# Reader-less TensorE products at the head of the seven-product stages and ahead of the gated product's first column sums

## The chip, the cores and the metric

The kernel runs on one core of a Trainium2 chip. The metric is the device time of one execution in microseconds (us), median over several runs. All data is float32. In the trace each float32 product shows as two TensorE records ("x8" is four products); a record's own duration includes pipeline latency, so the cost of a product in a stream is read from start to start.

## The reference, cut to what matters

The reference is a two-block model on 1024 tokens of width 1024. Block one has three mixers side by side, whose outputs are concatenated and projected, and then a gated addition; block two has two layers, each with a mixer, its output projection, and an expert layer:

```python
mix = jnp.concatenate([y_rg, y_gdn, y_s5], axis=-1)          # width 2048
h = h + mix @ w_out[i]                                        # "wout"
gate = jax.nn.sigmoid(rms_norm(h, ple_norm_g[i]) @ ple_w_gate[i])
h = h + gate * (p[i] @ ple_w_proj[i])                         # "ple"
...
# layer 0 of block two: y_x = concat([a_x, b_x]) @ w_out      # "abo"
# layer 1 of block two: (u * v) @ gm_w_out, width 2048        # "gmo0", "gmo1"
x = x + gt1 * yx
```

The factors `gt1` and the other adaLN columns come from `silu(cond) @ w_mod + b_mod`, one matrix-vector product of 1024 by 6144 for each layer.

## The kernel before, in words

The program is a chain of stages. Each stage has one block with an instruction stream for each engine, and ends with a barrier over all engines (line 78); so the first instruction of a stage on any engine can't start before the last work of the stage ahead.

**Seven-product stages.** `stage_seven` (line 2150) computes `H += LT.T @ W` for 1024 by 1024 outputs by a scheme with seven block products instead of eight: the table `SEVEN` lists for each product the sum of blocks of the left side, the sum of blocks of the right side, and where the result is added. VectorE makes the sums of blocks, chunk by chunk (`sa`, line 2345, and `sb_`, line 2353), TensorE multiplies (line 2301 for the first six products, line 2313 for the seventh), VectorE adds the PSUM banks to H (line 2364). Within a product the chunk index k runs outside, and four token tiles t run inside, each with its own PSUM bank. The first product needs the first block sum of VectorE for its left side; its right side is a block of weights that was loaded earlier (`first.w`). Where the output has a gain row, VectorE also scales each weight chunk first (line 2340). In this code `stage_seven` is called four times: "wout" and "abo" once, "gmo" twice (lines 4600, 4625, 4644).

**The gated product.** `stage_gemm` (line 2029) is called once, as "ple". Its TensorE stream makes 16 units u of (column half, token tile): eight chunk products with `ple_w_gate` into one bank, two chunk products with `ple_w_proj` into another (line 2086). ScalarE takes the sigmoid (line 2099), VectorE multiplies and adds (lines 2116 and 2117). Beside this, `ModColumns` computes the adaLN columns: the weights of `w_mod` are streamed in by the SP queue (line 1965), VectorE accumulates them per partition, weighted with the condition (lines 1979 and 1985; 16 operations for each of the units 0 to 3, 8 for each later one, issued in `side` after each unit's own work), and TensorE turns the sums into columns: `md.turn`, called after unit u for group u - 2, waits until VectorE has finished that group (`s_used`) and issues 4 or 8 products with a moving operand of one column into bank 7 (line 1997). "Turn 0" below is the one after unit 2.

**Products without a reader.** `keep_clock` (line 91, the products on line 95) issues a number of 128 by 128 by 512 products of the identity with itself into a bank that nobody reads before it is overwritten. The kernel before has nine calls of it, one of them at the head of `stage_gemm` (line 2073).

Of the kernel before, what the change touches and what calls it, by code (L numbers as in the profile page):

```python
# [90 lines left out]
def keep_clock(eng, C, bank, count):  # L91

    moving = C.ident[:, :].unsqueeze(1).to_broadcast([P, BANK // P, P])
    for _ in range(count):
        eng.matmul(C.ps[bank][:, :].rearrange("p (a b) -> p a b", a=BANK // P), C.ident[:, :], moving, start=True, stop=True)  # L95
# [1933 lines left out]
def stage_gemm(nc, C, A, name, srcs, H, mode, gain_row=None, turned=None, extra=None):  # L2029

    NC_ = D // BANK
    ns = len(srcs)
    with Stage(nc, name) as st:
        ws = [st.sb(f"w{i}", [P, 2, K, BANK]) for i, (_, _, K) in enumerate(srcs)]
        tmp = st.sb("tmp", [P, 2, BANK])
        s_w = [[[st.sem(f"w{i}_{c}_{j}") for j in range(len(rows))] for c in range(NC_)] for i, (_, rows, _) in enumerate(srcs)]  # L2040
        s_mm = [st.sem(f"mm{i}") for i in range(ns)]
        gain = st.sb("gain", [P, D]) if gain_row is not None else None
        s_t = st.sem("turnedrows")
        s_sg, s_v, s_ev, s_g = st.sem("sig"), st.sem("dve"), st.sem("evac"), st.sem("gain")
        md = ModColumns(st, C, A, *extra) if extra else None
        nq = 3 if md else 4
        block = st.block()

        @block.sync
        def _(eng):  # L2050
            for c in range(NC_):
                for i, (_, rows, K) in enumerate(srcs):
                    nb = ws[i].shape[1]
                    if c >= nb:
                        eng.wait_ge(s_mm[i], NT * (c - nb + 1))
                    for j, (ps, ks, W) in enumerate(rows):
                        eng.dma_start(ws[i][ps, c % nb, ks, :], W[:, :, c * BANK:(c + 1) * BANK]).then_inc(s_w[i][c][j], 16)
                if turned and c == 0:
                    eng.dma_start(turned[0][:, :, :], turned[1].rearrange("(k p) s -> p k s", p=P)).then_inc(s_t, 16)
            if gain is not None:  # L2060
                eng.dma_start(gain[:, :], gain_row.partition_broadcast(P)).then_inc(s_g, 16)
            if md:
                md.loads(eng)
                md.store(eng)

        @block.gpsimd
        def _(eng):
            if md:
                md.norm_gains(eng)

        @block.tensor
        def _(eng):
            keep_clock(eng, C, 0, 4)
            for c in range(NC_):
                for t in range(NT):
                    u = c * NT + t
                    for i, (LT, rows, K) in enumerate(srcs):
                        if u >= nq:
                            eng.wait_ge(s_ev, u + 1 - nq)
                        if turned and u == 0 and i == ns - 1:  # L2080
                            eng.wait_ge(s_t, 16)
                        for k in range(K):
                            for j, (_, ks, _) in enumerate(rows):
                                if t == 0 and k == ks.start:
                                    eng.wait_ge(s_w[i][c][j], 16)
                            ins = eng.matmul(C.ps[(u % nq) * ns + i][:, :], LT[:, k, t * P:(t + 1) * P],  # L2086
                                             ws[i][:, c % ws[i].shape[1], k, :], start=(k == 0), stop=(k == K - 1))
                        ins.then_inc(s_mm[i], 1)
                    if md and 2 <= u < SHARE + 2:
                        md.turn(eng, u - 2)  # L2090

        @block.scalar
        def _(eng):
            if mode == "gate":
                for u in range(NC_ * NT):
                    eng.wait_ge(s_mm[0], u + 1)
                    if u >= 2:
                        eng.wait_ge(s_ev, u - 1)
                    eng.activation(tmp[:, u % 2, :], C.ps[(u % nq) * ns][:, :], ACT.Sigmoid).then_inc(s_sg, 1)

        @block.vector
        def _(eng):
            step = Steps(eng, s_v)
            side = md.sums(eng) if md else iter(())
            if gain is not None:
                eng.wait_ge(s_g, 16)
            for c in range(NC_):
                for t in range(NT):
                    u = c * NT + t
                    h = H[:, t, c * BANK:(c + 1) * BANK]  # L2110
                    eng.wait_ge(s_mm[ns - 1], u + 1)
                    ps = C.ps[(u % nq) * ns + ns - 1][:, :]
                    tm = tmp[:, u % 2, :]
                    if mode == "gate":
                        eng.wait_ge(s_sg, u + 1)
                        step(eng.tensor_tensor(tm, tm, ps, ALU.mult))
                        eng.tensor_tensor(h, h, tm, ALU.add).then_inc(s_ev, 1)
                    elif gain is not None:
                        if u >= 2:
                            eng.wait_ge(s_ev, u - 1)  # L2120
                        step(eng.tensor_tensor(tm, ps, gain[:, c * BANK:(c + 1) * BANK], ALU.mult))
                        eng.tensor_tensor(h, h, tm, ALU.add).then_inc(s_ev, 1)
                    else:
                        eng.tensor_tensor(h, h, ps, ALU.add).then_inc(s_ev, 1)
                    if md and u < SHARE + 2:
                        for _ in range(16 if u < 4 else 8):
                            next(side, None)
                    if md and u == SHARE + 2:
                        md.finish(eng)
# [20 lines left out]
def stage_seven(nc, C, A, name, LT, rows, K, H, first, gained=False, room=None, extra=None, norm=None, after=None):  # L2150

    K2, TH, NP = K // 2, NT // 2, len(SEVEN)
    with Stage(nc, name) as st:
# [6 lines left out]
        md = ModColumns(st, C, A, *extra, wt[:, 0:first.NK, 0:BANK].rearrange("p (s k) c -> p s k c", k=KQ)) if extra else None  # L2160
# [99 lines left out]
        def _(eng):  # L2260
# [11 lines left out]
            def operands(p, k):  # L2272
                a, b, _ = SEVEN[p]
                if len(a) > 1:
                    eng.wait_ge(s_a, K2 * na[p] + k + 1)
                    left = sa[:, k, :]
                else:
                    th, kh, _ = a[0]
                    left = LT[:, kh * K2 + k, half(th)]
                if len(b) > 1:  # L2280
                    eng.wait_ge(s_b, K2 * nb[p] + k + 1)
                    right = sb_[:, k, :]
                else:
                    kh, c, _ = b[0]
                    ready(eng, kh, c, k)
                    right = weight(kh, c, k)
                return left, right

            def free(p, t):
                q, t0 = divmod(TH * p + t - nbk, TH)  # L2290
                if q >= 0:
                    eng.wait_ge(s_acc, nacc[q] + (t0 + 1) * len(SEVEN[q][2]))

            for p in range(NP):
                if p + 1 < NP:
                    for k in range(K2):
                        left, right = operands(p, k)
                        for t in range(TH):
                            if k == 0:
                                free(p, t)  # L2300
                            ins = eng.matmul(bank(p, t), left[:, t * P:(t + 1) * P], right, start=(k == 0), stop=(k == K2 - 1))
                            if k == K2 - 1:
                                ins.then_inc(s_mm, 1)
                        if k < K2 - 1:
                            ins.then_inc(s_ch, 1)
                        if md and (p, k) in TURNS:
                            md.turn(eng, TURNS[p, k])
                else:
                    for t in range(TH):
                        free(p, t)  # L2310
                        for k in range(K2):
                            left, right = operands(p, k)
                            ins = eng.matmul(bank(p, t), left[:, t * P:(t + 1) * P], right, start=(k == 0), stop=(k == K2 - 1))  # L2313
                        ins.then_inc(s_mm, 1)
                        if md and t == 0:
                            md.turn(eng, SHARE - 1)
                        if norm:
                            turn(t)
# [2407 lines left out]
```

## Time and profile before

| | us |
|---|---|
| median of 3 runs | 4503.54 |
| lowest and highest run | 4497.92, 4506.18 |
| the profiled execution's own time | 4503.68 |
| its span from the first to the last instruction | 4501.7 |
| mean granted TensorE clock (1 = full) | 0.969 |

The profile is of one execution. TensorE is busy for 4191.2 us of the span (93%), VectorE for 62%, ScalarE 23%, GpSimd 15%. TensorE's clock has two levels, 1.2 and 2.4 GHz; the profile gives the granted share, 0.50 or 1.00, for any stretch. In the timeline a line gives start, length, engine, source line, what was written from what, the number of records, and in brackets how long the engine was idle before and what released it.

### The profile page before, as it was taken

To read this page: it belongs to the slowest core of one execution; us is meant where nothing else is said; L and a number is where in the kernel's file an instruction comes from. 1 tells how busy PE (TensorE), PEld (TensorE's weight loads), DVE (VectorE), ACT (ScalarE), POOL (GpSimd) and SP (SyncE) were. 2 spreads that over 40 slices of the span, in tenths; PEclk is the share of its full clock that TensorE was granted. 3 is DMA by queue.
4 is the path that set the end of the run, shared out by engine and by line. 5 is a ranking of instruction groups with operands and counts; after the bars stand their busy time and mean duration, and the time that the engine had idled before them with its cause. 6 is when DMAs were issued, how large, how long until landed. Compare 5 with 4: busy or idle time off the path is not lost. (4 is left out here: it accounts for less than half of the span.)

```text
span 4501.7 us, 42704 instructions
## 1 busy us (share of the span) xinstructions
PE 4191.2 (93%) x15104; PEld 2019.6 (45%) x15104; DVE 2796.4 (62%) x4383; ACT 1054.7 (23%) x2003; POOL 659.8 (15%) x499
## 2 busy tenths in 40 slices
PE   8999999997899999887889999989999998999996
PEld 3444444694444454446533333334454543333332
DVE  3555564544677416665767777755656566778775
ACT  3334553255010211273121111113210112111111
POOL 1010110200000001293102222210000000222221
PEclk9999999998999999998999999999999999999998
DMA  5122224546527311107149999962011115999995
GB/s 116 46 66 70 66 68 147 166 135 237 151 89 248 92 54 58 56 1 214 50 149 335 338 344 328 331 225 89 0 62 63 52 38 209 334 327 331 339 344 207
DMA packets 495135, 739.96 MB, mean 164 GB/s; under 512 B 131094, under 2 KB 237430, under 8 KB 494968
## 3 DMA queue, kind: packets, MB, share of 16 engines
q1 hardware_dynamic: 471752, 694.28, 44.6%
q0 software_dynamic: 10016, 36.18, 3.1%
q10 hardware_dynamic: 13200, 7.34, 0.6%
q8 instruction: 96, 1.57, 0.1%
q14 instruction: 71, 0.58, 0.0%
HBM read 660.65 MB, written 77.06 MB: 164 GB/s over the span
## 5 line engine op out<-in xcount | busy, mean ns | idle before, releaser
L514 PE MATMUL ps<-hT,pr_w 128*128 128x512 f32 x1344 | 590.7, 597 | 5.1 <-issue 3.8
L514 PEld LDWEIGHTS ps<-hT,pr_w 128*128 128x128 f32 x1344 | 255.2, 192 | 321.2 <-issue 318.3
L2754 PE MATMUL ps<-X,moe_hT 128*128 128x512 f32 x512 | 222.4, 592 | 0.0
L2754 PE MATMUL ps<-moe_wd,moe_hT 128*128 128x512 f32 x512 | 222.4, 592 | 0.0
L95 PE MATMUL ps<-ident 128*128 128x512 f32 x318 | 155.3, 649 | 29.9 <-PEq L78 29.9
L2861 DVE TENSOR_TENSOR ffn_w12g<-ffn_w12g,ffn_w11g 128x1024 f32<-128x1024 f32 x64 | 78.2, 1222 | 156.0 <-DMA ffn_w11u<-in_moe_w_up 156.0
L2754 PEld LDWEIGHTS ps<-moe_wd,moe_hT 128*128 128x128 f32 x512 | 96.0, 190 | 114.8 <-issue 114.8
L2754 PEld LDWEIGHTS ps<-X,moe_hT 128*128 128x128 f32 x512 | 96.0, 190 | 114.8 <-issue 114.8
L2364 DVE TENSOR_TENSOR X<-X,ps 128x512 f32<-128x512 f32 x192 | 118.2, 682 | 33.7 <-PE ps L2313 32.5
L2693 POOL TENSOR_TENSOR moe_xg<-moe_xT 128x256 f32<-128x256 f32 x16 | 78.0, 4875 | 388.3 <-ACT moe_xT L2817 361.2
L4539 POOL TENSOR_SCALAR attn_Sc<-attn_Sc,attn_rd 128x640 f32<-128x640 f32 (+1 forms) x64 | 116.6, 1843 | 55.6 <-DVE attn_rd L4520 55.6
L2488 POOL MEMSET route_wr<- 128x256 f32 x2 | 0.6, 311 | 838.2 <-POOLq L78 838.2
L2735 PE MATMUL ps<-ffn_w22g,moe_xg 128*64 128x512 f32 x256 | 119.3, 600 | 3.8 <-POOL moe_xg L2698 2.1
L894 DVE TENSOR_SCALAR pr_cv<-pr_raw,pr_gw 128x1024 f32<-128x1024 f32 x24 | 20.0, 834 | 163.2 <-ACT pr_raw L680 163.1
L2735 PE MATMUL ps<-ffn_w22u,moe_xg 128*64 128x512 f32 x256 | 119.7, 601 | 0.0
L2086 PE MATMUL ps<-ple_w,mix 128*128 128x512 f32 x256 | 117.0, 611 | 0.0
L95 PEld LDWEIGHTS ps<-ident 128*128 128x128 f32 x318 | 65.6, 210 | 114.0 <-issue 113.9
L2735 PE MATMUL ps<-ffn_w21u,moe_xT 128*64 128x512 f32 x256 | 115.1, 592 | 0.0
L2735 PE MATMUL ps<-ffn_w11g,moe_xg 128*64 128x512 f32 x256 | 115.1, 592 | 0.0
L2735 PE MATMUL ps<-ffn_w12u,moe_xg 128*64 128x512 f32 x256 | 115.1, 592 | 0.0
L2735 PE MATMUL ps<-ffn_w12g,moe_xg 128*64 128x512 f32 x256 | 115.1, 592 | 0.0
L2735 PE MATMUL ps<-ffn_w21g,moe_xT 128*64 128x512 f32 x256 | 115.1, 592 | 0.0
(821 smaller groups left out, 8980.3 us busy)
## 6 DMA issues: line engine op xcount, KB each, us to landing
moe_wd<-in_moe_w_down SPq DMA_DIRECT2D x32, 2048.0 KB, 17.2
X<-in_moe_w_down SPq DMA_DIRECT2D x32, 2048.0 KB, 18.6
ffn_w12g<-in_moe_w_gate SPq DMA_DIRECT2D x32, 1024.0 KB, 8.4
ffn_w12u<-in_moe_w_up SPq DMA_DIRECT2D x32, 1024.0 KB, 11.9
ffn_w21g<-in_moe_w_gate SPq DMA_DIRECT2D x32, 1024.0 KB, 12.6
ffn_w21u<-in_moe_w_up SPq DMA_DIRECT2D x32, 1024.0 KB, 14.0
ffn_w11g<-in_moe_w_gate SPq DMA_DIRECT2D x60, 512.0 KB, 10.7
ffn_w11u<-in_moe_w_up SPq DMA_DIRECT2D x60, 512.0 KB, 12.3
```

The lines of the kernel that those rows point to most:

```text
L95: eng.matmul(C.ps[bank][:, :].rearrange("p (a b) -> p a b", a=BANK // P), C.ident[:, :], moving, start=True, stop=True)
L514: ins = eng.matmul(C.ps[r % NRING][:, :], w[:, (n // 2) % NW, k, (n % 2) * P:(n % 2 + 1) * P], HT[:, k, half * BANK:(half + 1) * BANK], st ...
L894: step(eng.tensor_scalar(out, r[:, 0:SEQ], wt[:, 0:1], None, ALU.mult))
L2086: ins = eng.matmul(C.ps[(u % nq) * ns + i][:, :], LT[:, k, t * P:(t + 1) * P], ws[i][:, c % ws[i].shape[1], k, :], start=(k == 0), stop=(k ...
L2364: eng.tensor_tensor(h, h, bank(p, t), ALU.add if sg > 0 else ALU.subtract).then_inc(s_acc, 1)
L2488: eng.memset(wr[:, :, :], 0.0).then_inc(s_z, 1)
L2693: eng.tensor_tensor(xs[:, 0, :, :], x21, x22, ALU.add).then_inc(s_S, 1)
L2735: ins = eng.matmul(C.ps[bank][TH * m:TH * (m + 1), :], left(x, q, k), rows(b, m, q, k), start=(k == 0), stop=(k == QK - 1), tile_position= ...
L2754: ins = eng.matmul(C.ps[6 + half][:, :], hT[:, QK * h + k, :], down(q, h)[:, k, half * BANK:(half + 1) * BANK], start=(h == 1 and k == 0), ...
L2861: eng.tensor_tensor(piece(out, m, q, c), piece(a, m, q, c), piece(b, m, q, c), ALU.subtract).then_inc(s_T, 1)
L4539: ins = eng.tensor_scalar(Sc[q][:, g, h, lo:], Sc[q][:, g, h, lo:], rd[q][:, i:i + 1], None, ALU.mult)
```

## The change

Two calls of `keep_clock` are added; nothing is removed or moved. Three products go into bank 0 at the head of TensorE's stream in every `stage_seven`, with no wait in front of them. Four products go into bank 7 in `stage_gemm`, behind unit 2's products and ahead of turn 0.

```diff
@@ -2086,6 +2086,8 @@
                             ins = eng.matmul(C.ps[(u % nq) * ns + i][:, :], LT[:, k, t * P:(t + 1) * P],
                                              ws[i][:, c % ws[i].shape[1], k, :], start=(k == 0), stop=(k == K - 1))
                         ins.then_inc(s_mm[i], 1)
+                    if md and u == 2:
+                        keep_clock(eng, C, 7, 4)
                     if md and 2 <= u < SHARE + 2:
                         md.turn(eng, u - 2)
 
@@ -2291,6 +2293,7 @@
                 if q >= 0:
                     eng.wait_ge(s_acc, nacc[q] + (t0 + 1) * len(SEVEN[q][2]))
 
+            keep_clock(eng, C, 0, 3)
             for p in range(NP):
                 if p + 1 < NP:
                     for k in range(K2):
```

The function that both call:

```python
def keep_clock(eng, C, bank, count):

    moving = C.ident[:, :].unsqueeze(1).to_broadcast([P, BANK // P, P])
    for _ in range(count):
        eng.matmul(C.ps[bank][:, :].rearrange("p (a b) -> p a b", a=BANK // P), C.ident[:, :], moving, start=True, stop=True)
```

## Rows read from the trace of the kernel before

**Rows 1.** The page, busy time of TensorE over the span.

```profile
PE 4191.2 (93%) x15104; PEld 2019.6 (45%) x15104; DVE 2796.4 (62%) x4383; ACT 1054.7 (23%) x2003; POOL 659.8 (15%) x499
```

**Rows 2.** Timeline of TensorE at the four heads, first 32 records, and 32 following.

```profile
1109.66 16.08 PE L2301 MATMUL ps<-wout_firstw,wout_sumA 128*128 128x512 f32 x32 [5.71 <-DVE wout_sumA L2345]
...
2174.02 16.38 PE L2301 MATMUL ps<-abo_firstw,abo_sumA 128*128 128x512 f32 x32 [3.65 <-DVE abo_sumA L2345]
2190.24 13.90 PE L2301 MATMUL ps<-abo_w,abo_sumA 128*128 128x512 f32 x32
2203.97 2.31 PE L2301 MATMUL ps<-abo_sumB,hA 128*128 128x512 f32 x5
...
3389.43 16.25 PE L2301 MATMUL ps<-gmo_firstw,gmo_sumA 128*128 128x512 f32 x32 [5.41 <-DVE gmo_sumA L2345]
...
3615.98 15.62 PE L2301 MATMUL ps<-gmo_firstw,gmo_sumA 128*128 128x512 f32 x32 [5.41 <-DVE gmo_sumA L2345]
```

**Rows 3.** Stretches: length, busy us (records) of five engines, TensorE's granted clock, DMA.

```profile
1108.92:1109.66 0.74, 0.00 (x0) 0.00 (x0) 0.74 (x2) 0.00 (x0) 0.00 (x0) 0.50 0.03 11
2172.60:2174.02 1.42, 0.00 (x1) 0.00 (x1) 1.35 (x3) 0.00 (x0) 0.00 (x0) 0.50 0.01 4
3388.01:3389.43 1.42, 0.00 (x1) 0.00 (x1) 1.35 (x3) 0.00 (x0) 0.00 (x0) 0.50 0.27 43
3614.55:3615.98 1.43, 0.00 (x0) 0.00 (x1) 1.35 (x3) 0.00 (x0) 0.00 (x0) 0.96 0.26 43
...
2174.02:2178.81 4.79, 4.79 (x6) 2.19 (x7) 3.55 (x6) 0.00 (x0) 0.00 (x0) 0.50 1.01 224
...
3615.98:3619.26 3.28, 3.28 (x4) 1.51 (x5) 3.28 (x6) 0.00 (x0) 0.00 (x0) 0.50 0.98 350
1353.12:1356.20 3.08, 3.08 (x4) 1.48 (x5) 0.00 (x0) 1.24 (x1) 0.00 (x0) 0.50 0.60 191
...
1384.66:1387.00 2.34, 0.00 (x1) 0.00 (x0) 2.31 (x4) 0.00 (x0) 0.00 (x0) 0.99 1.05 388
```

**Rows 4.** Timeline of the SP queue: first issue of "wout", "ple" and the second "gmo".

```profile
1108.87 12.05 SPq L2209 DMA_DIRECT2D wout_w<-in_w_out  x14
...
1353.07 1.91 SPq L2057 DMA_DIRECT2D ple_w<-in_ple_w_gate  x4
...
3614.50 3.11 SPq L2209 DMA_DIRECT2D vG<-in_gm_w_out  x6
```

**Rows 5.** Timeline of TensorE in "ple".

```profile
1353.12 5.22 PE L95 MATMUL ps<-ident 128*128 128x512 f32 x8 [2.16 <-PEq L78]
...
1390.03 3.57 PE L1997 MATMUL ps<-ones,ple_modacc 128*128 128x1 f32 x16 [5.37 <-DVE ple_modacc L1985]
1393.47 8.96 PE L2086 MATMUL ps<-ple_w,mix 128*128 128x512 f32 x16
...
1405.68 7.11 PE L2086 MATMUL ps<-ple_w,mix 128*128 128x512 f32 x16
...
1414.97 1.95 PE L1997 MATMUL ps<-ones,ple_modacc 128*128 128x1 f32 x16 [0.45 <-DVE ple_modacc L1985]
1416.78 8.81 PE L2086 MATMUL ps<-ple_w,mix 128*128 128x512 f32 x16
...
1427.43 1.95 PE L1997 MATMUL ps<-ones,ple_modacc 128*128 128x1 f32 x16
```

**Rows 6.** Timeline of VectorE in "ple".

```profile
1378.74 0.88 DVE L1979 TENSOR_SCALAR ple_modacc<-ple_modw,cond 128x512 f32<-128x512 f32 x2 [9.79 <-DMA ple_modw<-in_w_mod]
...
1417.07 10.31 DVE L1985 SCALAR_TENSOR_TENSOR ple_modacc<-ple_modw,cond,ple_modacc 128x512 f32<-128x512 f32 x14
...
1466.54 0.69 DVE L2116 TENSOR_TENSOR ple_tmp<-ple_tmp,ps 128x512 f32<-128x512 f32 x1 [1.95 <-PE ps L2086]
```

**Rows 7.** Timeline of VectorE in "wout", around the end of the first product.

```profile
1139.52 0.69 DVE L2345 TENSOR_TENSOR wout_sumA<-mix 128x512 f32<-128x512 f32 x1 [2.74 <-PE ps L2301]
```

## The prediction

> **What bounds the kernel now.** The page comes first: TensorE is busy for 93% of the span [rows 1], so whatever lengthens its stream where it is the bound lengthens the run. The change adds only TensorE work, 3 products at each of four heads and 4 in "ple", 16 in all. Next comes TensorE's timeline at the places touched, then the granted clock there, then the engine for which TensorE waits.
>
> At the heads TensorE stands idle for 3.65 to 5.71 us, released by VectorE's first block sum, and its first 32 records then take 16.08, 16.38, 16.25 and 15.62 us, where 32 records at full clock take 13.90 [rows 2]. The excess, 2.18, 2.48, 2.35 and 1.72 us, is half the time spent at half clock: the longest such stretch is 4.79 us and the shortest 3.28, both at 0.50 [rows 3]. So the head clock costs 8.73 us over the kernel, and that is all that can be had back there.
>
> How much of the idle time can the new products use? They stand behind the stage's barrier. In "ple", whose head already has such products, SP's first issue is at 1353.07 and TensorE's first product at 1353.12 [rows 4, 5]: TensorE is past the barrier 0.05 us after SP. By SP's issues the new products can start at about 1108.92 in "wout" and 3614.55 in the second "gmo" [rows 4], and likewise in the other two. The first real product starts 0.74, 1.42, 1.42 and 1.43 us later [rows 3]: that is the cover. The greater part of the idle time lies in the stage ahead, where the change puts nothing. The same rows give the clock just there: 0.50 at three heads and 0.96 at the fourth [rows 3]. At three heads the clock has fallen before the new products can begin.
>
> In "ple" the order of waits is another. Turn 0 comes after 5.37 us of idle time; it takes 3.57 us and the 16 records behind it 8.96, where such groups take 1.95 and 7.11 at full clock [rows 5]. The lost 1.62 + 1.85 = 3.47 us look like a gain to be had. But VectorE, which makes the sums that the turns read, runs without a pause from 1378.74, when the first weights land, until its first wait for TensorE, which ends at 1466.54 [rows 6].
>
> **The change part by part: the heads.** One record costs (2203.97 - 2190.24) / 32 = 0.429 us from start to start at full clock [rows 2]; three products are six records, 2.57 us at full clock and 5.15 at half. Let s be the start of the first real product now, c the cover, d the time at half clock counted from the first product, and W the work at full clock. Now the stream ends at s + W + d/2. After, it begins c earlier and has 2.57 us more work: s - c + 2.57 + W + d'/2, with d' counted from the first new product. If the clock needs as long to rise from its first product as now (d' = d), the shift is 2.57 - c: 1.83, 1.15, 1.15 and 1.14 us, in sum +5.27 us. The products raise the clock earlier, but by the cover only, and that is worth half the cover; the rest of them delays the real product.
>
> What stands for d' = d is that the four heads and the head of "ple" agree: with real products the clock rises 3.28 to 4.79 us after the first, and with the reader-less products of "ple" it is still at 0.50 for at least 3.08 us after the first [rows 3]. Those 8 records take 5.22 us where eight at full clock would take about 3.5, so the rise falls inside them [rows 5]. Reader-less products raise the clock as real ones do, and not faster.
>
> The bounds: if the clock never fell at the heads, d' = 0, and the sum loses 8.73: 5.27 - 8.73 = -3.46 us. If the rise counted only from the first real product, all three products would run at half clock and d would follow in full: 2.57 more at each head, 5.27 + 4 x 2.57 = +15.6 us. I take +5.27, nearest to the five stretches measured.
>
> The time of a rise varies between executions of equal code: the two "gmo" heads have the same 5.41 us of idle time before them, and lose 2.35 and 1.72 us [rows 2]. The Trainium skill, "TensorE: Matmul & The Clock Gate", Part 1, What's actually happening, says the number of products at the lower clock is run-variable and should not be fitted to a specific count; by it the sum would be no single number but anything between the bounds, and the two "gmo" heads agree.
>
> Does the shift reach the end? In "abo" and "gmo" the next records follow without a pause [rows 2], so the stream is the bound. In "wout", VectorE waits for TensorE near the end of the first product, 2.74 us [rows 7], and its later sums and adds, for which TensorE waits in turn, start from there; the shift passes through in full. The identity and bank 0 are free at the barrier, no DMA is issued, no queue is passed, and nobody waits for the new products but the stream behind them.
>
> **The change part by part: "ple".** Four products, 3.43 us, start at about 1384.5 at a clock of 0.99 [rows 3], and end at about 1387.9, before turn 0 can start at 1390.03: hidden under VectorE's sums. If VectorE finished its sums at once, they would cost the whole 3.43 us. Turn 0 and the unit behind it may then run at full clock, up to 3.47 us earlier. What is late next is VectorE: group 3 ends at 1417.07 + 10.31 = 1427.38, and turn 3 starts at 1427.43 [rows 5, 6]. VectorE has no wait for TensorE on the way there, so nothing moves that end; TensorE's earlier units become waits ahead of turns 1, 2 and 3, some 2 us each. Gain at turn 3: 0. Behind turn 3 TensorE is the bound (VectorE waits for it at 1466.54). The bounds: 3.47 gained, which the unbroken VectorE stream excludes, and a loss: ahead of turn 2, 0.45 us of idle time and 1.95 us of one-column products are followed by a unit of 8.81 instead of 7.11 us [rows 5]. A new wait ahead of turn 3 can bring the same 1.70 us behind it, where nothing absorbs it. I take 0, and keep +1.70 for the range.
>
> **Sum.** 4 heads +5.27, "ple" 0. The profiled execution took 4503.68 us, its span 4501.7 and 1.98 around it; with +5.27 that is 4508.95, say 4509.0. It is 0.14 us from the median of the runs shown, 4503.54, so the same figure holds against the median. One measurement of this kernel can tell about 0.2%, 9.0 us, from no change; +5.3 us is 0.12%, no measurable change.
>
> **The rivals.**
> *Faster: the gaps are filled.* The new products lie wholly in idle time, the clock stays up, and "ple" keeps its gain: -8.73 - 3.47 = -12.2 us, 4491.5. For it: the idle time of 5.4 to 5.7 us is longer than the 2.57 us of the products [rows 2]. Against it: only 0.74 to 1.43 us of it lies behind the barrier, with the clock at half already at three heads [rows 3]. Chance 0.04. The Trainium skill, same page, Why this matters for your kernels, advises against gaps between bursts of products; by that rule this is the outcome. The rows agree that the clock falls in the gap, but the change fills only its end.
> *No net cost at the heads.* The rise comes so much earlier that the lower clock is mostly avoided: 0 to -3.46 us, about 4502. For it: at the second "gmo" the clock is still at 0.96 ahead of the products. Chance 0.10.
> *Slower: the reader-less products are paid at half clock.* The place is the four heads, the price 5.15 - c each, +15.6 us, 4519.3. It decides for slower once the half-clock time of at least two heads does not shorten for the work that is added. For it: three heads begin at 0.50. Against: the products at the head of "ple". Chance 0.14, with the cases in which the 1.70 us of "ple" and late rises at the heads add up to over 9 us.
> *The change doesn't reach its places.* Its description speaks of five stages, the code has four; if the products were dispatched only with the first real one, c is 0 and d counts from there: 4 x 2.57 = 10.3 us with the clock as now, less what rises earlier. Chance 0.04, half of it slower.
> The forecast keeps 0.68.
>
> **How the numbers follow.** Faster by over 0.2% is the first rival: 0.04. Slower is the third and half of the last: 0.16. Within 0.2% are the forecast, the second rival and the rest: 0.68 + 0.10 + 0.02 = 0.80. The range goes from 4500.2 (-3.46), rounded to 4500, to the forecast with 1.70 of "ple" and late rises at two heads (5.27 + 1.70 + 2 x 2.57 = 12.1, 4515.8), rounded to 4515. It leaves out the first rival and most of the third.
>
> **What would show it.** In the changed kernel the line of `keep_clock` has 32 records more. Right: at each head six such records start within 0.1 us of SP's first issue, at half clock mostly; the real product starts 1 to 4 us later than now against that issue, and its 32 records take nearer to 13.90 us. In "ple" turn 0 takes about 1.9 us, idle time of about 2 us appears ahead of turns 1 to 3, and the time from VectorE's first sum to turn 3, now 48.7 us, stays. Wrong: the real product starts with VectorE's first sum as before; turn 3 comes earlier against VectorE's first sum; or a head's half-clock time is as long behind the new products as it was without them.

## The result, and the profile after

The median goes from 4500.11 us (20 runs, 4497.40 to 4508.29) to 4514.69 us (20 runs, 4507.11 to 4524.05). The medians differ by 14.6 us; the ratio of the runs is 1.0028 with a 95% interval of 1.0021 to 1.0034, that is 9.5 to 15.3 us, about 12.6, where 5.3 were forecast. It is slower by over 0.2%; the prediction had given a change within 0.2% a chance of 0.80. The median lies 0.3 us inside the upper end of the range, 4515. That is luck: the range is built on 4503.68 us, and the kernel before came out 3.6 us quicker in these runs. As a change the range ends at +12.1 us, and the measured 12.6 lies just beyond it. The profiled execution took 4510.99 us, its span 4508.9. Line numbers behind the change are higher by 2 or 3.

The page after, TensorE's busy time and the group of `keep_clock`:

```profile
PE 4201.0 (93%) x15136; PEld 2021.8 (45%) x15136; DVE 2795.9 (62%) x4383; ACT 1054.3 (23%) x2003; POOL 659.5 (15%) x499
...
L95 PE MATMUL ps<-ident 128*128 128x512 f32 x350 | 182.3, 683 | 45.3 <-PEq L78 45.3
```

TensorE has 32 records and 9.8 us more than in [rows 1]. They are where the text put them. Timeline of the SP queue, first issues of "wout", "ple" and the second "gmo", after:

```profile
1099.03 12.48 SPq L2211 DMA_DIRECT2D wout_w<-in_w_out  x14
...
1344.40 1.91 SPq L2057 DMA_DIRECT2D ple_w<-in_ple_w_gate  x4
...
3618.40 5.07 SPq L2211 DMA_DIRECT2D vG<-in_gm_w_out  x6
```

Timeline of TensorE at the four heads, after:

```profile
1099.08 5.44 PE L95 MATMUL ps<-ident 128*128 128x512 f32 x6 [4.96 <-PEq L78]
1104.33 13.92 PE L2304 MATMUL ps<-wout_firstw,wout_sumA 128*128 128x512 f32 x32
1118.09 2.31 PE L2304 MATMUL ps<-wout_w,wout_sumA 128*128 128x512 f32 x5
...
2166.63 5.46 PE L95 MATMUL ps<-ident 128*128 128x512 f32 x6 [2.17 <-PEq L78]
2171.89 14.32 PE L2304 MATMUL ps<-abo_firstw,abo_sumA 128*128 128x512 f32 x32
...
3385.22 5.46 PE L95 MATMUL ps<-ident 128*128 128x512 f32 x6 [3.99 <-PEq L78]
3390.47 14.31 PE L2304 MATMUL ps<-gmo_firstw,gmo_sumA 128*128 128x512 f32 x32
...
3618.45 5.27 PE L95 MATMUL ps<-ident 128*128 128x512 f32 x6 [4.08 <-PEq L78]
3623.56 13.90 PE L2304 MATMUL ps<-gmo_firstw,gmo_sumA 128*128 128x512 f32 x32
```

How a head is read: from SP's first issue to the first record behind the 32, at "wout" 1118.09 - 1099.03 = 19.06 us; before, 1109.66 - 1108.87 and the 15.93 us to the next start made 16.72. The six new records start 0.04 to 0.05 us after SP's issue, and the first real record follows 5.11 to 5.26 us after them, twice the 2.57 of full clock; the 32 real ones are back near 13.90 [rows 2].

To compare whole stages, the time between the first SP issues of one stage and the next is used (us; "gmu 2" is the short stage between the two "gmo"). The last rows are differences to the profile before. The second and fourth are repeats, experiments 9 and 10.

```
                      wout     ple     abo   gmo 1   gmu 2   gmo 2
before              244.20  171.89  118.67  101.59  124.95  120.28
before, repeated     +0.34   +0.43   +0.13   -0.02    0.00   -0.02
after                +1.17   +2.03   +3.35   +1.89   +4.79   +2.45
after, repeated      +0.96   +2.21   +0.34   +1.79   +4.65   +2.46
```

These six make 15.7 and 12.4 us, but a whole execution does not differ by that much: the profiled one was 7.3 us longer than that of the kernel before, and the repeat 8.5 us longer than the other repeat. Most of the gap lies ahead of "wout", where no code was changed: SP's first issue there comes at 1108.87 and 1108.10 us before, at 1099.03 and 1103.41 after. In experiments 1 and 6, which leave "wout" alone, it comes at 1108.5 and 1108.4; in 2, 3, 5 and 7, with products at its head, at 1102.6 to 1103.5. The granted clock up to 1098 us is 0.97 in the first four and 0.98 in the others. Why is not shown, nor whether the timed runs share it; so a sum of stages can be held against the timed difference only roughly.

**A loss that was in no term.** "gmu 2" has no new product, yet it is 4.8 us longer. Granted clock after (columns as in [rows 3]): the four heads, from the first new record to the rise of the clock, and 10 us of that stage.

```profile
1099.08:1104.37 5.29, 5.29 (x7) 2.19 (x8) 4.90 (x8) 0.00 (x0) 0.00 (x0) 0.50 0.82 266
2166.63:2172.74 6.11, 6.11 (x7) 2.47 (x8) 4.91 (x8) 0.00 (x0) 0.00 (x0) 0.50 0.79 173
3385.22:3391.30 6.08, 6.08 (x7) 2.49 (x8) 5.51 (x9) 0.00 (x0) 0.00 (x0) 0.50 0.76 268
3618.45:3623.40 4.95, 4.95 (x6) 2.16 (x7) 4.87 (x9) 0.00 (x0) 0.00 (x0) 0.50 0.67 201
3490.50:3500.50 10.00, 10.00 (x42) 9.10 (x42) 2.90 (x6) 0.00 (x0) 0.00 (x0) 0.50 1.03 378
```

The same 10 us before:

```profile
3490.50:3500.50 10.00, 9.62 (x71) 8.46 (x71) 5.88 (x12) 0.00 (x0) 0.00 (x0) 1.00 1.00 335
```

TensorE's timeline of this stage, before:

```profile
3489.61 0.41 PE L3305 MATMUL ps<-ident,mix_ws 128*128 128x128 f32 x2 [1.53 <-PEq L78]
...
3492.04 2.05 PE L3318 MATMUL ps<-gmu_wsT,vG 128*128 128x128 f32 x16
```

And after:

```profile
3488.72 0.41 PE L3308 MATMUL ps<-ident,mix_ws 128*128 128x128 f32 x2 [1.53 <-PEq L78]
...
3491.76 3.78 PE L3321 MATMUL ps<-gmu_wsT,vG 128*128 128x128 f32 x16
...
3496.62 3.78 PE L3321 MATMUL ps<-gmu_wsT,vG 128*128 128x128 f32 x16
...
3501.09 2.05 PE L3321 MATMUL ps<-gmu_wsT,vG 128*128 128x128 f32 x16
```

The idle time at the start is the same 1.53 us. Behind it the clock now falls to 0.50 for 10 us in which TensorE is busy throughout; before it did not fall. Two groups of 16 take 3.78 instead of 2.05 us.

**"ple".** TensorE's timeline after:

```profile
1344.44 6.49 PE L95 MATMUL ps<-ident 128*128 128x512 f32 x8 [2.16 <-PEq L78]
...
1376.52 3.60 PE L95 MATMUL ps<-ident 128*128 128x512 f32 x8
1381.70 1.95 PE L1997 MATMUL ps<-ones,ple_modacc 128*128 128x1 f32 x16 [1.58 <-DVE ple_modacc L1985]
1383.50 8.81 PE L2086 MATMUL ps<-ple_w,mix 128*128 128x512 f32 x16
...
1406.63 2.22 PE L1997 MATMUL ps<-ones,ple_modacc 128*128 128x1 f32 x16 [1.83 <-DVE ple_modacc L1985]
...
1419.10 1.95 PE L1997 MATMUL ps<-ones,ple_modacc 128*128 128x1 f32 x16
1420.91 8.81 PE L2086 MATMUL ps<-ple_w,mix 128*128 128x512 f32 x16
```

VectorE's first sum there, after:

```profile
1370.40 0.88 DVE L1979 TENSOR_SCALAR ple_modacc<-ple_modw,cond 128x512 f32<-128x512 f32 x2 [9.42 <-DMA ple_modw<-in_w_mod]
```

The eight added records are hidden, and turn 0 takes 1.95 instead of 3.57 us; but the unit behind it still takes 8.81, against 8.96 [rows 5]. From VectorE's first sum to turn 3 it is 1419.10 - 1370.40 = 48.70 us, as it was [rows 5, 6]. The unit behind turn 3 takes 8.81 us where such a unit takes 7.11 at full clock: 1.70 us that nothing absorbs. With a first sum 0.33 us later against SP's issue (26.00 against 25.67) that is the stage's +2.03. The products at the head of "ple", where no code was changed, took 6.49 us instead of 5.22; VectorE's wait for the first weights hides this.

**"abo".** The stage is 3.35 us longer, its head only 1.77. Behind the head the clock fell once more, from 2261.5 to 2264.9 us (0.50; before, 1.00 in the same work), where eight records of short products took 1.97 instead of 1.10 us and the next eight records 4.21 instead of 3.60. The repeat did not have this fall.

### The profile page after: what moved, and what is told of

Same layout as the page of the kernel before. It is cut to its first block and busy times, and to the rows that moved or that the text cites. A ratio compares the mean times of both kernels' runs of the same rounds, so it can differ in the third digit from the quotient of the medians.

```text
span 4508.9 us, 42768 instructions
## 1 busy us (share of the span) xinstructions
PE 4201.0 (93%) x15136; PEld 2021.8 (45%) x15136; DVE 2795.9 (62%) x4383; ACT 1054.3 (23%) x2003; POOL 659.5 (15%) x499
## 5 line engine op out<-in xcount | busy, mean ns | idle before, releaser
L95 PE MATMUL ps<-ident 128*128 128x512 f32 x350 | 182.3, 683 | 45.3 <-PEq L78 45.3
L95 PEld LDWEIGHTS ps<-ident 128*128 128x128 f32 x350 | 75.2, 220 | 143.1 <-issue 143.0
L2738 PE MATMUL ps<-ffn_w11u,moe_xg 128*64 128x512 f32 x256 | 115.1, 592 | 0.0
## 6 DMA issues: line engine op xcount, KB each, us to landing
ffn_w21g<-in_moe_w_gate SPq DMA_DIRECT2D x32, 1024.0 KB, 12.6
```

Of the source, the lines that this page charges most:

```text
L2738: ins = eng.matmul(C.ps[bank][TH * m:TH * (m + 1), :], left(x, q, k), rows(b, m, q, k), start=(k == 0), stop=(k == QK - 1), tile_position= ...
```

## The experiments

There are eleven experiments; all ratios are against runs of the kernel before on the same chip, with the 95% interval in brackets. Experiments 1 to 3 take the change apart, 5 to 7 ask for the loss in "gmu 2", 4, 8 and 11 test another place for the products, and 9 and 10 repeat both kernels. `keep_clock(eng, C, bank, n)` makes n products without a reader, two records each.

**1. "ple" alone, and 2. the heads alone.** Against the kernel before, the first has only the first part of this diff, the second only the last line:

```diff
+                    if md and u == 2:
+                        keep_clock(eng, C, 7, 4)
...
+            keep_clock(eng, C, 0, 3)
```

> Only the four products ahead of turn 0. Theory (VectorE sets turn 3): the time from VectorE's first sum to turn 3 stays 48.7 us, idle time of 1.5 to 2 us appears ahead of turn 0 and of one or more later turns, and the unit behind turn 3 takes 7.1 to 8.8 us instead of 7.1; the whole is 0 to 1.7 us slower. Rival (the greater part of the slowdown of some 13 us is here, through the clock behind later turns): 5 us or more slower. Rival (the gain of turn 0 arrives): 3 us faster, with turn 3 at 45 us. The four heads, unchanged here, should again show a stretch at half clock behind the first product.

> Only the three products at the four heads. Theory: from SP's first issue to the 33rd record of the first product each head is 1.5 to 2.5 us longer than before (16.7, 17.7, 17.6 and 17.0 us), in sum 8, so 6 to 10 us slower. Rival (products paid at half clock on top of the old stretch): 3.7 to 4.4 each, 15.6 in sum. Rival (the products are covered): 0 or faster.

"ple" alone: the ratio is 0.9994 (0.9984 to 1.0005), no measurable change; its stage is 0.05 us longer. TensorE in that run, turns 0, 1 and 3:

```profile
1389.82 1.95 PE L1997 MATMUL ps<-ones,ple_modacc 128*128 128x1 f32 x16 [1.58 <-DVE ple_modacc L1985]
...
1402.29 2.35 PE L1997 MATMUL ps<-ones,ple_modacc 128*128 128x1 f32 x16 [1.83 <-DVE ple_modacc L1985]
1404.50 10.09 PE L2086 MATMUL ps<-ple_w,mix 128*128 128x512 f32 x16
...
1427.22 1.95 PE L1997 MATMUL ps<-ones,ple_modacc 128*128 128x1 f32 x16 [0.55 <-DVE ple_modacc L1985]
1429.03 7.11 PE L2086 MATMUL ps<-ple_w,mix 128*128 128x512 f32 x16
```

Turn 0 is quick and the lost time comes back behind turn 1 (10.09 us); turn 3 stands 48.69 us behind VectorE's first sum, and the unit behind it runs at full clock. The heads alone: the ratio is 1.0021 (1.0011 to 1.0031), about 9.5 us, most of the change. The heads shifted by 2.38, 0.30, 1.79 and 1.97 us, 6.4 in sum; "abo" is below the expected 1.5 to 2.5. The stages: "wout" +0.87, "ple" +2.23, "abo" +0.30, "gmo 1" +1.79, "gmu 2" +4.65, "gmo 2" +2.46. So the 2 us of "ple" come without any product added there:

```profile
1422.65 1.95 PE L1997 MATMUL ps<-ones,ple_modacc 128*128 128x1 f32 x16 [1.35 <-DVE ple_modacc L1985]
1424.46 8.81 PE L2086 MATMUL ps<-ple_w,mix 128*128 128x512 f32 x16
```

This is the heads-only kernel: with the head of "wout" changed, a slow unit in "ple" stands behind turn 3, where it costs. Not every change in or ahead of "wout" does this: "ple" is longer by 2.75 us in 5, 1.94 in 7 and 2.08 in 4, but by 0.03 in 3 and by 0.45 and 0.50 in 8 and 11.

**3. Six products at the heads, none in "ple".**

```diff
+            keep_clock(eng, C, 0, 6)
```

> Six products at the four heads instead of three, none in ple. Theory (the clock rises some 5 to 6 us after the first product, whoever reads it): the three more run at full clock for the most part and cost 2.57 us each head, so 18 us slower than the kernel before and 10 more than with three. Rival (only products with real operands raise the clock): the three more run at half clock, 5.15 us each head, and the half-clock stretch lasts into the real products: 28 us slower.

The ratio is 1.0046 (1.0030 to 1.0062), 20.7 us, and the median is 10.4 us above that of the heads with three products, as expected. The 28 us of the rival lie at the very end of the interval, so the trace has to decide. Two of the heads:

```profile
1102.60 8.02 PE L95 MATMUL ps<-ident 128*128 128x512 f32 x12 [4.96 <-PEq L78]
1110.46 13.90 PE L2302 MATMUL ps<-wout_firstw,wout_sumA 128*128 128x512 f32 x32
...
3395.70 8.35 PE L95 MATMUL ps<-ident 128*128 128x512 f32 x12 [3.99 <-PEq L78]
```

At all four heads 12 records take 8.02 to 8.35 us where six took 5.27 to 5.46: three more products cost 2.6 to 2.9 us, near the 2.57 of full clock, and all 32 real records then take 13.90. So the clock rises among products without a reader. If it rose with real products only, the six more records would have cost 5.15.

**5. All heads but the first "gmo", and 6. the first "gmo" alone** (neither with "ple"):

```diff
+            if name != "gmo0":    # 6: if name == "gmo0":
+                keep_clock(eng, C, 0, 3)
```

> Three products at the heads of wout, abo and the second gmo, none at the first gmo, none in ple. Theory (a head's products also move where the clock falls in the stage behind it): the stage behind the first gmo, whose first work is short products, is back at 125.0 us between first issues (before 124.95; 129.7 with the products), the first gmo at 101.6, and the whole is some 6.5 us faster than with all four heads: 3 to 5 us slower than before. Rival (that stage's 4.7 us come from elsewhere or vary from run to run): it stays near 129.7.

> Three products at the head of the first gmo alone. Theory: that stage 1.8 us longer (103.4), the stage behind it 4.7 us longer (129.7), all others as before: 5 to 7 us slower. Rival (the clock behind varies from run to run): the stage behind at 125.0, in sum 2 us slower.

Without the first "gmo" (5): the ratio is 1.0010 (1.0001 to 1.0019), and "gmu 2" is 0.08 us longer. With it alone (6): "gmo 1" +1.71 and "gmu 2" +4.60. So what the stage behind loses hangs on the head of the first "gmo". The profiles of the other kernels agree: "gmu 2" kept its length in all four that leave this head as it was (before, 9, 1, 5), and lost time in all that changed it without a guard in "gmu 2", 4.6 to 4.8 us each but in 3, which lost 1.6. The time of 6 is a miss: its ratio is 1.0004 (0.9994 to 1.0013), at most +5.9 us, where 5 to 7 were expected and its two stages in the trace show +6.3. The profiled execution, 4514.08 us, was the longest of its twelve (4498.26 to 4514.08); whether the others have the fall is not shown.

**7. The change, and two products more in "gmu", ahead of TensorE's wait for the short weights.**

```diff
+            keep_clock(eng, C, 0, 2)
             eng.wait_ge(s_wc, GR)
```

> The changed kernel with two more products in both stages ahead of the gmo stages, behind their first transposes, where TensorE waits for VectorE's copy. Theory (the 4.7 us of the stage behind the first gmo are a fall of the clock behind short products and short waits): no fall there; its length 125.0 to 126.5 us, and the first of the two stages 1.3 us longer; the whole 2 to 4 us faster than the changed kernel, 9 to 11 slower than before. Rival (the loss there has another cause): 131 us there, and the whole slower than the changed kernel by 2.6 us.

The ratio is 1.0011 (1.0000 to 1.0021), about 5 us, where 9 to 11 were expected. "gmu 2" is +1.06 instead of +4.79, and the clock did not fall there; the stage ahead of the first "gmo" is longer by the same 1.06. Head of the first "gmo" and "gmu 2" of this kernel:

```profile
3394.32 2.81 PE L95 MATMUL ps<-ident 128*128 128x512 f32 x6 [3.99 <-PEq L78]
...
3495.84 1.88 PE L95 MATMUL ps<-ident 128*128 128x512 f32 x4
...
3498.29 2.05 PE L3322 MATMUL ps<-gmu_wsT,vG 128*128 128x128 f32 x16
```

A miss beside it: the head of the first "gmo", with the same 3.99 us of idle time, met the full clock (2.81 us for six records), and the stage took 1.12 us less than before. The two products added upstream are the only difference in the code; it is one profile. Since the head changed with it, 7 alone does not show that the guard kept the clock in "gmu 2"; 8 against 11 below does.

**4. The products ahead of the barrier,** at the tail of the stages before "wout" and "gmo", with one product left at the "gmo" heads:

```diff
+            eng.wait_ge(s_ln, 2 * HEADS)
+            keep_clock(eng, C, 0, 4)
...
+            eng.wait_ge(s_acc, nacc[NP - 1])
+            keep_clock(eng, C, 4, 3)
...
+            if name.startswith("gmo"):
+                keep_clock(eng, C, 0, 1)
```

> Products without a reader at the end of the stages ahead instead: four behind the last product of the stage ahead of wout, three behind that of the stages ahead of both gmo, before the barrier, and one at the head of both gmo; none in abo, none in ple. Theory (the idle time lies ahead of the barrier and can only be filled there): the clock stays at 1.00 through the barrier, the first 32 records of wout and both gmo take 13.9 to 14.3 us at full clock, each head from SP's first issue is 1.7 to 2.4 us shorter, and the whole is 5 to 7 us faster. Rival (the barrier moves back by the products' time): the stage's first issue comes later by what the products last beyond VectorE's last operation, and the gain is given back. Rival (the clock falls in the rest of the gap anyway): no change.

The ratio is 0.9990 (0.9980 to 1.0000). Both "gmo" heads reached their 33rd record 15.31 us after SP's issue, 2.25 and 1.63 us earlier than before, and that issue stands 0.80 to 0.81 us behind VectorE's last operation of the stage ahead, as before. In "wout", with a tail but no product behind the barrier, the clock was not held: 2.28 us of idle time remained and the 32 records took 15.70. And "gmu 2" lost 4.7 us, "ple" 2.1, which takes back most of the gain in this profile.

**8. Tails and one product at all four heads, with a guard in "gmu 2", and 11. the same without the guard.** Added to 4, which loses its condition on the name; the first lines are the tail ahead of "abo":

```diff
+                if i >= 5:
+                    eng.wait_ge(s_f, 1)
+                    keep_clock(eng, C, 2, 2 if i == 7 else 1)
...
+            if part:               # 8 alone
+                keep_clock(eng, C, 0, 2)
```

> Products ahead of the barrier at all four heads: four behind the last product ahead of wout, three behind those ahead of both gmo, four spread over the waits of the last transposes ahead of abo; one product behind the barrier at each head; two in the stage between both gmo, behind its first transposes. None in ple. Theory: the clock is at 1.00 at all four heads, each first product's 32 records take 13.9 to 14.2 us, the heads are 2.2, 2.4, 2.2 and 1.7 us shorter, the stage between both gmo is at 125 to 126.5: 6 to 9 us faster than before. Rival (each gain is given back by a fall of the clock somewhere else): no faster than 3 us.

> The kernel with products ahead of the barrier at all four heads, without the two products in the stage between both gmo. Theory: that stage falls into half clock behind its first short products and takes 129.6 us, 3.6 more than with them; heads as in that kernel; the whole 1 to 5 us faster than before. Rival: 125.0 there, and 1 us faster than with them.

The ratio of 8 is 0.9988 (0.9977 to 1.0000), of 11 0.9991 (0.9982 to 0.9999). TensorE at the heads of "wout" and the second "gmo" of 8:

```profile
1098.14 3.60 PE L95 MATMUL ps<-ident 128*128 128x512 f32 x8
1103.27 1.10 PE L95 MATMUL ps<-ident 128*128 128x512 f32 x2 [1.53 <-PEq L78]
1104.20 13.90 PE L2304 MATMUL ps<-wout_firstw,wout_sumA 128*128 128x512 f32 x32
...
3609.05 14.00 PE L2304 MATMUL ps<-gmo_firstw,gmo_sumA 128*128 128x512 f32 x32 [0.33 <-DVE gmo_sumA L2348]
```

The stretches ahead of these two heads, with the granted clock:

```profile
1098.14:1104.20 6.06, 4.53 (x11) 1.81 (x10) 4.62 (x6) 0.69 (x1) 0.00 (x0) 1.00 0.00 1
...
3603.48:3609.05 5.57, 3.83 (x10) 1.25 (x8) 4.44 (x8) 0.63 (x1) 0.00 (x0) 1.00 0.08 16
```

The clock is at 1.00 throughout, and all four heads are 1.6 to 2.4 us shorter than before instead of 1.8 to 2.3 longer. Only some 0.1% reaches the time, 5.4 and 4.1 us, barely over what the intervals resolve; the rival of 8, no faster than 3 us, is not excluded. The changed kernel, by its own ratio, is 0.28% slower than the kernel before. Ahead of "abo" a part is given back: SP's issue comes 1.47 us behind VectorE's last operation in 8, before 0.96. In 11 "gmu 2" lost 4.73 us again, in 8 it cost 1.06: with equal heads, the guard alone kept the clock there (one profile each). The timed runs do not tell the two apart.

**9 and 10. Both kernels again,** one execution each, nothing changed:

> The kernel before once more, for a second profile. Theory (where the clock falls is set by the program): from wout's first issue on, the stage lengths are within 0.3 us of the first profile at both gmo stages and the stage between (101.6, 125.0, 120.3), and the four heads lose 2.2, 2.5, 2.4 and 1.7 us again, whatever the part ahead of wout takes. Rival (chance of the execution): the stage between both gmo is at 129.7 in this one, or a head's loss differs by over 0.5 us.

> The changed kernel once more. Theory: heads at 19.1, 19.5, 19.4 and 18.9 us from first issue to the 33rd record, the stage between both gmo at 129.7 us. Rival (chance): that stage at 125.0, or heads that differ by over 0.5 us.

They took 4503.39 and 4511.92 us; their stages stand in the table above. "abo" of 10 is a miss, 1.4 us from what was expected; all else at the heads agrees. From SP's first issue to the 33rd record (us):

```
                      wout     abo   gmo 1   gmo 2
before               16.72   17.69   17.56   16.94
before, repeated     16.87   17.81   17.53   16.92
after                19.06   19.46   19.44   18.90
after, repeated      19.03   18.03   19.34   18.91
```

## Why the prediction was right and where it was off

**What held.** The cover was as small as read: the six records start 0.05 us after SP's issue, the clock is at 0.50 (at the second "gmo" too, where 0.96 was read before), and their greater part is paid. Products without a reader raise the clock (3). The change reached its four heads. In "ple" turn 0 gained, the gain waited for VectorE, and the 48.7 us stayed (1). The waits forecast ahead of turns 1 to 3 came only in part: after the change there is one, 1.83 us ahead of turn 2. The rivals "the gaps are filled" and "no net cost at the heads" fell.

**The term of the heads was too small.** The forecast was 2.57 - c each, +5.27 us; by the table the heads shifted by 2.34, 1.77, 1.88 and 1.96 us, +7.95, and 6.4 in the repeat. The step that failed is "if the clock needs as long to rise from its first product as now (d' = d)". With d' in place, the shift is 2.57 - c + (d' - d)/2, so the clock's own loss grew by 0.5 to 0.8 us a head and d' is 1.0 to 1.6 us longer than d. The granted clock shows it directly. From the first product to the rise it took 5.29, 6.11, 6.08 and 4.95 us after the change; before it was 4.79 in "abo", 3.28 in the second "gmo" [rows 3], and in the other two:

```profile
1109.66:1113.89 4.23, 4.23 (x5) 1.85 (x6) 4.16 (x7) 0.00 (x0) 0.00 (x0) 0.50 0.91 303
...
3389.43:3394.00 4.57, 4.57 (x6) 1.99 (x7) 4.16 (x7) 0.00 (x0) 0.00 (x0) 0.50 0.98 345
```

The time that was added, 1.1 to 1.7 us, is about the cover. Counted from SP's first issue, the clock rises after 5.34, 6.15, 6.12 and 5.00 us, before after 5.02, 6.26, 6.04 and 4.76. So "The products raise the clock earlier, but by the cover only" failed here: they started earlier by the cover, and the clock did not rise earlier for it. The price is not a fixed one either. At "abo" the repeat shifted only 0.34 us, with the rise 3.2 us after the first product, and in 5 and 7 the second "gmo" shifted 1.19, near the forecast's 1.14, since there the clock fell only behind its first products. Why the rise stands where it does is not shown.

**"The shift passes through in full" failed in "wout".** Its head is 2.34 us later, its stage 1.17. Two stretches later in the stage, of which the first stands behind a wait for VectorE, after:

```profile
1172.26 6.42 PE L2304 MATMUL ps<-wout_sumB,mix 128*128 128x512 f32 x10 [8.30 <-DVE X L2367]
...
1213.25 8.97 PE L2304 MATMUL ps<-wout_sumB,mix 128*128 128x512 f32 x16
```

And before:

```profile
1179.83 7.39 PE L2301 MATMUL ps<-wout_sumB,mix 128*128 128x512 f32 x10 [8.52 <-DVE X L2364]
...
1221.07 9.82 PE L2301 MATMUL ps<-wout_sumB,mix 128*128 128x512 f32 x16
```

They are 0.97 and 0.85 us shorter, since the clock is at 0.50 for 3.79 and 3.76 us of them, before for 5.74 and 5.46: the head's shift moved work out of two later stretches of low clock. Two waits for VectorE on the way changed by -0.22 and +0.72 us.

**The sum had no term for the stages behind.** Its largest error in the profiles is "gmu 2", +4.8 us: the sum took the clock of every other stage as fixed. Experiments 5 and 6 show that the loss comes with the head of the first "gmo", and 8 against 11, with the granted clock, that it is the clock. Next comes "ple", taken as 0 with +1.70 as the upper bound. The bound was paid, but not for the reason given, a new wait ahead of turn 3: there is none in the profile after the change, and the heads alone bring the same loss without any product in "ple" (2). With "wout" 1.0, "ple" 2.2, "abo" 0.3, "gmo 1" 1.8, "gmu 2" 4.7 and "gmo 2" 2.5 the repeat's sum is 12.4 us. That it lies so near the measured 12.6 proves little, as that execution as a whole was only 8.5 us longer than the other repeat; how much each stage has in the timed difference is not shown.

**The slow rival** was nearest in size with its 15.6 us, but it wanted them at the heads alone, with the real records as slow as before. The new products are indeed paid at half clock, yet the real records are quick again, and the heads lost half of that sum.

**Still open:** why the clock falls in "gmu 2" behind the same idle time that it passed unharmed before, whether every timed execution has this fall (the time of 6, and 8 and 11 being alike, speak against it), why "abo" varied, and why the stretch ahead of "wout" was shorter in the changed kernel's profiles.

## What to carry to other kernels

Products that are to keep a clock up go ahead of the barrier, into idle time in which the clock is still at its full level, with one more behind it (at "wout" the tail alone did not do, 4 against 8); behind the barrier alone they were paid at the lower clock, less the little cover that is left. Even so the gain here was about 0.1% of the time. Read the granted clock at the very point where the filler can start, not the length of the gap. And sum up a clock change over the stages that follow too: compare their lengths, since a shift can move a fall into a stage that nobody touched. Repeat both profiles before trusting such a list: two of the differences here, in "abo" and ahead of "wout", were not the same in the second.

## What was not expected of the hardware

The clock's falls and rises repeat with the program at most places, though not at all of them. The head losses of the kernel before agree within 0.15 us between its two profiles, and its "gmo" and "gmu 2" stages within 0.02; of the changed kernel's four heads three agree within 0.10. "abo" of the changed kernel does not, nor does its stretch ahead of "wout", 1099.03 against 1103.41 us. A few products upstream move a fall: 3 at one head brought 4.6 to 4.8 us of loss 100 us later (change, 2, 6), and with two in "gmu" the next head was free of its loss (7, one profile). The Trainium skill, "TensorE: Matmul & The Clock Gate", Part 1, What's actually happening, says that the count of products at the lower clock varies from run to run; at these heads the two repeats bear that out only at "abo" of the changed kernel, 19.46 against 18.03 us. The prediction read the difference of the two "gmo" heads, 2.35 and 1.72 us, as such a variation, and the repeats show it to be a fixed one: 2.33 and 1.71 us in the second profile.
